# Early weight loads and a three-step norm pipeline in a transformer layer on eight cores

**Trace summary.** The page is one execution under the profiler, slowest core; times in us unless marked ns, Lnnn a source line. Parts: engine busy times, 40 slices in busy tenths (PEclk is TensorE's granted clock), DMA queues, the critical chain, the costliest instruction groups (busy, mean ns, idle before and its releaser), DMA issues.

```text
span 1422.9 us, 13993 instructions; the slowest of 8 cores (1408.3 to 1422.9 us)
## 1 busy us (share of the span) xinstructions
PE 1132.5 (80%) x5286; PEld 480.9 (34%) x5286; DVE 712.0 (50%) x751; ACT 496.9 (35%) x737; POOL 275.3 (19%) x226
## 2 busy tenths in 40 slices
PE   0422679579999995679999827839999999999996
PEld 0122253222222222234444313314444444444442
DVE  0276415346899984823333208711275248239248
ACT  0155449477888882322222104411101110110110
POOL 1066339580000000021110004431100100110000
PEclk9755799788999997879999959959999999999998
DMA  8643210205232201055252090073711630540314
GB/s 181 118 139 114 29 31 1 30 17 95 42 70 37 37 1 29 0 53 52 27 52 26 27 269 1 0 89 30 89 16 15 80 32 1 67 45 1 30 42 195
DMA packets 108117, 78.65 MB, mean 55 GB/s; under 512 B 77714, under 2 KB 95378, under 8 KB 107922
## 3 DMA queue, kind: packets, MB, share of 16 engines
q0 software_dynamic: 97392, 43.88, 25.6%
q1 hardware_dynamic: 10658, 33.88, 7.1%
HBM read 113.24 MB, written 8.39 MB: 85 GB/s over the span
## 4 chain that ended last, share of the span: by engine, by line
PE 62%; issue 11%; DMA 9%; DVE 8%; POOL 5%; ACT 5%; POOLq 0%; DVEq 0%; ACTq 0%
PE psall L867 22%; PE psall L764 14%; PE psall L890 8%; PE psall L616 4%; DMA mwr<-mod_w 3%; PE psall L569 3%; POOL t L459 2%; DMA wo<-w_out 2%; PE psall L477 2%; PE psall L322 2%; PE psall L574 2%; PE psall L679 2%; DVE rden L624 2%; ACT pT L577 2%; DVE tmpd L893 1%
## 5 line engine op out<-in xcount | busy, mean ns | idle before, releaser
L867 PE MATMUL psall<-h2T,wu 128*128 128x512 bf16 x1408 | 307.2, 381 | 17.8 <-DMA wu<-w_up 17.8
L867 PEld LDWEIGHTS psall<-h2T,wu 128*128 128x128 bf16 x1408 | 138.4, 98 | 185.9 <-DMA wu<-w_up 18.1
L871 DVE TENSOR_TENSOR actT<-psall,sil 128x512 bf16<-128x512 f32 x88 | 60.8, 692 | 254.8 <-PE psall L867 254.6
L870 ACT ACTIVATE sil<-psall 128x512 f32<-128x512 f32 x88 | 52.5, 597 | 384.9 <-PE psall L867 336.2
L577 ACT ACTIVATE pT<-psall 128x1024 bf16<-128x1024 f32 x160 | 159.4, 1024 | 39.6 <-PE psall L574 28.4
L624 DVE RECIPROCAL rden<-psall 64x512 f32<-64x512 f32 x43 | 144.3, 3355 | 25.3 <-PE psall L616 24.5
L890 PE MATMUL psall<-wd,actT 128*128 128x512 bf16 x704 | 152.6, 379 | 0.0
L229 POOL DMA_DIRECT2D wu<-w_up x44 | 38.6, 881 | 357.3 <-PE psall L867 356.8
L890 PEld LDWEIGHTS psall<-wd,actT 128*128 128x128 bf16 x704 | 68.8, 98 | 83.1
L893 DVE TENSOR_TENSOR tmpd<-psall,g2rep 128x512 f32<-128x512 f32 x128 | 88.1, 688 | 10.2 <-PE psall L890 4.0
L477 PE MATMUL psall<-hT,wring 128*128 128x512 bf16 (+1 forms) x336 | 79.9, 388 | 15.5 <-DMA wring<-w_in_p 15.5
(11 more groups left out here) (132 smaller groups left out, 1408.8 us busy)
## 6 DMA issues: line engine op xcount, KB each, us to landing
mwr<-mod_w POOLq DMA_DIRECT2D x12, 1024.0 KB, 11.0
wu<-w_up POOLq DMA_DIRECT2D x44, 256.0 KB, 5.4
xblk<-xext SPq DMA_DIRECT2D x18, 512.0 KB, 3.9
xacc<-xext SPq DMA_DIRECT2D x16, 512.0 KB, 22.1
out<-xacc SPq DMA_DIRECT2D x16, 512.0 KB, 2.6
mbr<-modb_rep SPq DMA_DIRECT2D x12, 256.0 KB, 6.0
wd<-w_down POOLq DMA_DIRECT2D x2, 1536.0 KB, 13.4
wd<-w_down POOLq DMA_DIRECT2D x2, 1280.0 KB, 11.7
```

What stands on the lines that cost most here:

```text
L867: T.op("pe", lambda e, k=k, ab=ab: e.matmul(ps[bs + ab][:], lhsT=wu[us][:, ab, k, :], rhs=h2T[:, k, cc * 512:(cc + 1) * 512], start=(k == ...
L871: T.op("dve", lambda e: e.tensor_tensor(out=actT[:, fi, cc * 512:(cc + 1) * 512], in0=ps[bs + 1][:], in1=sl[:], op=ALU.mult), reads=[PS(bs ...
```

**Timings so far.**

| quantity | value |
|---|---|
| time, median of 3 runs | 1425.46 us (1424.92 to 1428.34) |
| profiled execution: time, span | 1424.41 us, 1422.9 us |
| spans of the cores | 1408.3 to 1422.9 us |
| busy PE, DVE, ACT, POOL | 80%, 50%, 35%, 19% |
| A0, 67 to 143 us: granted clock | 0.52 |
| A1, 143 to 314 us; B, to 545 us | |
| AP, to 610 us; C1, to 814 us | |
| before the first projection of C2, 814 to 844 us | TensorE idle, DMA share 0.99, 237 GB/s |
| C2, 844 to 937 us | PE busy 67.73 us, DVE 65.33, ACT 38.66, POOL 38.00 |
| before the first matmul of D, 937 to 952 us | PE busy 0.25 us |
| D, 952 to 1423 us | PE busy 458.39 us |
| one residual add in C2 (DVE, L827) | 1.23 us |
| rotary product from PSUM (DVE, L453), with GpSimd at work beside it | 0.75 us |
| loads: wpl, wd, wu, one block of xacc | 1024, 1536, 256, 512 KB |

**Task.**

```python
h = modulate(rms_norm(x, norm1_g), sh1, sc1)
proj = h @ w_in                       # q | k | v | pool_in | gate logits
q = rope(rms_norm(heads(proj_q), q_norm_g)); k = rope(rms_norm(heads(proj_k), k_norm_g))
attn = window_attention(q, k, v, kc, vc, sink)       # band of +-128 tokens, and 256 context keys
a = attn @ w_attn_proj
p = multiscale_pool(pool_in, pool_w, pool_scale) @ w_pool_proj
ga, gp = split(sigmoid(gate_logits + gate_b))
x = x + g1 * ((ga * a + gp * p) @ w_out)
h = modulate(rms_norm(x, norm2_g), sh2, sc2)
u, b = split(h @ w_up)
x = x + g2 * ((silu(u) * b) @ w_down)
```

**Change tried.** Buffers are placed anew so that weights of a later stage have room of their own. wpl (pooling projection) is loaded at the start of B and not of AP; the first two sets of C1's weights at the start of AP; wo at the start of C1; the first feed-forward weights (wd0, wu0) at the start of C2. In A0 there are four xblk and four htok buffers for three and two, and the transpose is recorded one step later. In C2 the scale and shift of block it-2 is recorded ahead of the projection of block it, and the transpose is that of block it-3. One addition of the rotary embedding goes from GpSimd to VectorE.

```diff
@@ -279,8 +279,8 @@
     A1rep = at(OM + 18432, [128, D], F32, "A1rep")
     B1rep = at(OM + 22528, [128, D], F32, "B1rep")
     sqscr = at(OM + 26624, [128, D], BF16, "sqscr")
-    htok = [at(OM + 28672 + i * 2048, [128, D], BF16, "htok%d" % i) for i in range(2)]
-    xblk = [at(OX + i * 4096, [128, D], F32, "xblk%d" % i) for i in range(3)]
+    htok = [at(OX + 28672 + i * 2048, [128, D], BF16, "htok%d" % i) for i in range(4)]
+    xblk = [at(OX + i * 4096, [128, D], F32, "xblk%d" % i) for i in range(3)] + [at(OX + 36864, [128, D], F32, "xblk3")]
     modtmp = [at(OX + 12288 + i * 2048, [128, 512], F32, "modtmp%d" % i) for i in range(2)]
     cA1 = at(OX + 20480, [128, D], F32, "cA1")
     cB1 = at(OX + 24576, [128, D], F32, "cB1")
@@ -393,25 +393,25 @@
 
     def a0_s1(bi):
         src, Ar, Br, dstT, c0, dk = a0[bi]
-        xs = bi % 3
+        xs = bi % 4
         norm_block(src, xblk[xs][:], ("xblk", xs), "xblk%d" % xs, bi, Ar, Br, dstT, c0, dk, None, None, None, sqscr)
 
     def a0_s2(bi):
         src, Ar, Br, dstT, c0, dk = a0[bi]
-        xs = bi % 3
-        norm_mod(xblk[xs][:], [("xblk", xs)], xblk[xs][:], ("xblk", xs), bi, Ar, Br, htok[bi % 2], ("htok", bi % 2))
+        xs = bi % 4
+        norm_mod(xblk[xs][:], [("xblk", xs)], xblk[xs][:], ("xblk", xs), bi, Ar, Br, htok[bi % 4], ("htok", bi % 4))
 
     def a0_s3(bi):
         src, Ar, Br, dstT, c0, dk = a0[bi]
-        norm_tp(dstT, c0, dk, htok[bi % 2], ("htok", bi % 2), 4 + bi % 2)
-
-    for it in range(len(a0) + 2):
+        norm_tp(dstT, c0, dk, htok[bi % 4], ("htok", bi % 4), 4 + bi % 2)
+
+    for it in range(len(a0) + 3):
         if it < len(a0):
             a0_s1(it)
         if 0 <= it - 1 < len(a0):
             a0_s2(it - 1)
-        if 0 <= it - 2 < len(a0):
-            a0_s3(it - 2)
+        if 0 <= it - 3 < len(a0):
+            a0_s3(it - 3)
     T.barrier()
     if "hT" in dump_aps:
         dump("hT", hT[:], None)
@@ -456,7 +456,7 @@
                 T.op("dve", lambda e: e.scalar_tensor_tensor(out=sc["t2"][:, :n], in0=ps[ab + 1][:, :n], scalar=gcol[:, gci + 1:gci + 2],
                                                              in1=snT[:, t0:t0 + n], op0=ALU.mult, op1=ALU.mult),
                      reads=[PS(ab + 1), ("gcol",), ("ropet",)], writes=[(sck, "t2")])
-                T.op("pool", lambda e: e.tensor_tensor(out=sc["t1"][:, :n], in0=sc["t1"][:, :n], in1=sc["t2"][:, :n], op=ALU.add),
+                T.op("dve", lambda e: e.tensor_tensor(out=sc["t1"][:, :n], in0=sc["t1"][:, :n], in1=sc["t2"][:, :n], op=ALU.add),
                      reads=[(sck, "t1"), (sck, "t2")], writes=[(sck, "t1")])
                 T.op("pool", lambda e: e.tensor_tensor(out=dst, in0=sc["t1"][:, :n], in1=sc["sroot"][:, :n], op=ALU.mult),
                      reads=[(sck, "t1"), (sck, "sroot")], writes=dkeys)
@@ -535,6 +535,8 @@
     if stop_after == "A1":
         return finish()
 
+    wpl = at(OW + 27648, [128, 8, 512], BF16, "wpl")
+    dma_in("pool", wpl[:], wview(w_in, 0, 8, QW + 2 * KVW, 512), ("wpl",), "wpl")
     NPP = 10
     pT = [at(OM + i * 2048, [128, 2, 512], BF16, "pT%d" % i) for i in range(NPP)]
     rden = [at(OM + 20480 + i * 2048, [128, 512], F32, "rden%d" % i) for i in range(4)]
@@ -663,13 +665,26 @@
         return finish()
 
     pmT = at(OP, [128, 4, TOWN], BF16, "pmT")
-    wpl = at(OW, [128, 8, 512], BF16, "wpl")
-    ubuf = at(OW + 8192, [128, TEXT], F32, "ubuf")
-    sa = at(OW + 17408, [128, TEXT], F32, "sa")
-    sbb = at(OW + 26624, [128, TEXT], F32, "sbb")
+    c1w = []
+    for s in range(2):
+        o = OX + 32768 + s * 7168
+        c1w.append(dict(ga=at(o, [128, 8, 128], BF16, "wga%d" % s), gp=at(o + 2048, [128, 8, 128], BF16, "wgp%d" % s),
+                        wa=at(o + 4096, [128, 8, 128], BF16, "wa%d" % s), wp=at(o + 6144, [128, 4, 128], BF16, "wp%d" % s)))
+
+    def c1_load(j):
+        s_ = j % 2
+        cw = c1w[s_]
+        dma_in("pool", cw["ga"][:], wview(w_in, 0, 8, 2048 + j * 128, 128), ("c1w", s_, 0), "c1w%d_0" % s_)
+        dma_in("pool", cw["gp"][:], wview(w_in, 0, 8, 3072 + j * 128, 128), ("c1w", s_, 1), "c1w%d_1" % s_)
+        dma_in("pool", cw["wa"][:], wview(w_attn, 0, 8, j * 128, 128), ("c1w", s_, 2), "c1w%d_2" % s_)
+        dma_in("pool", cw["wp"][:], wview(w_pool, 0, 4, j * 128, 128), ("c1w", s_, 3), "c1w%d_3" % s_)
+
+    c1_load(0)
+    c1_load(1)
+    ubuf = at(OW, [128, TEXT], F32, "ubuf")
+    sa = at(OW + 9216, [128, TEXT], F32, "sa")
+    sbb = at(OW + 18432, [128, TEXT], F32, "sbb")
     diff = [at(OM + i * 4096, [128, TOWN], BF16, "diff%d" % i) for i in range(2)]
-    dma_in("pool", wpl[:], wview(w_in, 0, 8, QW + 2 * KVW, 512), ("wpl",), "wpl")
-
     ubufs = [ubuf, at(OM + 8192, [128, TEXT], F32, "ubuf2")]
 
     def ap_proj(gi, ci, t0, n):
@@ -743,15 +758,12 @@
         return finish()
 
     mergedT = at(OM, [128, 8, TOWN], BF16, "mergedT")
-    c1w = []
-    for s in range(2):
-        o = OW + s * 7168
-        c1w.append(dict(ga=at(o, [128, 8, 128], BF16, "wga%d" % s), gp=at(o + 2048, [128, 8, 128], BF16, "wgp%d" % s),
-                        wa=at(o + 4096, [128, 8, 128], BF16, "wa%d" % s), wp=at(o + 6144, [128, 4, 128], BF16, "wp%d" % s)))
-    sig = [dict(ga=at(OW + 14336 + s * 4096, [128, 512], F32, "sga%d" % s), gp=at(OW + 16384 + s * 4096, [128, 512], F32, "sgp%d" % s))
+    sig = [dict(ga=at(OW + 16384 + s * 4096, [128, 512], F32, "sga%d" % s), gp=at(OW + 18432 + s * 4096, [128, 512], F32, "sgp%d" % s))
            for s in range(2)]
-    tt_ = [dict(t1=at(OW + 22528 + s * 4096, [128, 512], F32, "ct1%d" % s), t2=at(OW + 24576 + s * 4096, [128, 512], F32, "ct2%d" % s))
+    tt_ = [dict(t1=at(OW + 24576 + s * 4096, [128, 512], F32, "ct1%d" % s), t2=at(OW + 26624 + s * 4096, [128, 512], F32, "ct2%d" % s))
            for s in range(2)]
+    wo = at(OW, [128, 8, D], BF16, "wo")
+    dma_in("pool", wo[:], wview(w_out, 0, 8, 0, D), ("wo",), "wo")
     def c1_unit(j, cc, un, s, cw):
         bs = 4 * (un % 2)
         sg = sig[un % 2]
@@ -782,10 +794,8 @@
     def c1_tile(j):
         s = j % 2
         cw = c1w[s]
-        dma_in("pool", cw["ga"][:], wview(w_in, 0, 8, 2048 + j * 128, 128), ("c1w", s, 0), "c1w%d_0" % s)
-        dma_in("pool", cw["gp"][:], wview(w_in, 0, 8, 3072 + j * 128, 128), ("c1w", s, 1), "c1w%d_1" % s)
-        dma_in("pool", cw["wa"][:], wview(w_attn, 0, 8, j * 128, 128), ("c1w", s, 2), "c1w%d_2" % s)
-        dma_in("pool", cw["wp"][:], wview(w_pool, 0, 4, j * 128, 128), ("c1w", s, 3), "c1w%d_3" % s)
+        if j >= 2:
+            c1_load(j)
         for cc in range(4):
             c1_unit(j, cc, j * 4 + cc, s, cw)
 
@@ -797,16 +807,17 @@
     if stop_after == "C1":
         return finish()
 
-    wo = at(OP, [128, 8, D], BF16, "wo")
-    tmp = [at(OW + i * 4096, [128, D], F32, "tmp%d" % i) for i in range(2)]
-    sq2 = at(OW + 8192, [128, D], BF16, "sq2")
-    htok2 = [at(OW + 10240 + i * 2048, [128, D], BF16, "htk2%d" % i) for i in range(2)]
-    dma_in("pool", wo[:], wview(w_out, 0, 8, 0, D), ("wo",), "wo")
+    tmp = [at(OW + 16384 + i * 4096, [128, D], F32, "tmp%d" % i) for i in range(3)]
+    sq2 = at(OW + 28672, [128, D], BF16, "sq2")
+    htok2 = [at(OW + 30720 + i * 2048, [128, D], BF16, "htk2%d" % i) for i in range(3)]
+    wd = [at(OP, [128, 6, D], BF16, "wd0"), at(OW + 20480, [128, 6, D], BF16, "wd1")]
+    wu = [at(OH + 32768, [128, 2, 8, 128], BF16, "wu0"), at(OW, [128, 2, 8, 128], BF16, "wu1"), at(OW + 4096, [128, 2, 8, 128], BF16, "wu2")]
+    dma_in("pool", wd[0][:, 0:FPASS[0][1], :], w_down[0:FPASS[0][1] * 128, :].rearrange("(f p) n -> p f n", p=128), ("wd", 0), "wd0")
+    dma_in("pool", wu[0][:, 0, :, :], wview(w_up, 0, 8, 0, 128), ("wu", 0, 0), "wu0_0")
+    dma_in("pool", wu[0][:, 1, :, :], wview(w_up, 0, 8, DFF, 128), ("wu", 0, 1), "wu0_1")
     for blk in range(16):
         xk = ("xacc", blk)
         dma_in("sp", xacc[:, blk, :], xext[128 + blk * 128:256 + blk * 128, :], xk, "xin%d" % blk)
-    tmp.append(at(OW + 14336, [128, D], F32, "tmp2"))
-    htok2.append(at(OW + 18432, [128, D], BF16, "htk22"))
 
     def c2_s1(blk):
         xk = ("xacc", blk)
@@ -834,13 +845,13 @@
     def c2_s3(blk):
         norm_tp(h2T, blk * 128, ("h2T", blk), htok2[blk % 3], ("htk2", blk % 3), 6 + blk % 2)
 
-    for it in range(16 + 2):
+    for it in range(16 + 3):
+        if 0 <= it - 2 < 16:
+            c2_s2(it - 2)
         if it < 16:
             c2_s1(it)
-        if 0 <= it - 1 < 16:
-            c2_s2(it - 1)
-        if 0 <= it - 2 < 16:
-            c2_s3(it - 2)
+        if 0 <= it - 3 < 16:
+            c2_s3(it - 3)
     T.barrier()
     if "xmid" in dump_aps:
         dump("xmid", xacc[:], None)
@@ -850,11 +861,9 @@
         return finish()
 
     actT = at(OM, [128, 6, TOWN], BF16, "actT")
-    wu = [at(OW + i * 4096, [128, 2, 8, 128], BF16, "wu%d" % i) for i in range(3)]
-    sil = [at(OW + 12288 + i * 2048, [128, 512], F32, "sil%d" % i) for i in range(2)]
```

(14 more changed lines are left out.)

**Outcome.** Faster: a run takes 4.4% less time than it did.

The changed kernel takes 1363.52 us (median of 9 executions, beside 1426.04 us for the kernel before on the same chip); the ratio is 0.956, with a 95% interval of 0.9548 to 0.9572. The profiled execution has a span of 1361.3 us on its slowest core, 61.6 us less than before; its cores take 1349.8 to 1361.3 us. Medians are of all executions, but ratios and intervals leave out those in which the cores of one die had a lower granted clock, which leaves one execution of the run with the early loads alone (in its three others the cores of the undisturbed die took at most 1365.7 to 1366.3 us).

The account below looks back on a forecast made before the run. Bound by whole-core weight waits behind barriers, GpSimd in query tiles, and VectorE and GpSimd taking turns in both norm stages. Sum: 1425 - 60 (loads) + 5 (debts) - 7 (rotary addition) = 1363 us, range 1350 to 1378.

Parts of the forecast that it names:

- four weight loads: In the chain of waits: loads of 8.8, 6.1, 30.9 and 14.2 us, issued a stage earlier, expected gone, 60 us together.
- two debts: Costs set against the early loads: about 3 us at the start of C2, 2 us in B.
- The debt in attention: In B: wpl goes ahead of the first modulation chunk, and TensorE may wait 2 us for it.
- The gain around the output projection: At C2 and D: loads of 30.9 and 14.2 us gone, first residual block behind the barrier costing about 3 us.
- The rotary addition: In A1's query tiles: half of GpSimd's work goes to VectorE, ScalarE then sets the pace, 7 us saved.
- The deeper norm pipelines: In A0 and C2: should bring nothing; 3.5 us a block in A0 at any depth, 4.9 us in C2.
- the 11 us that the prediction left open: In C2: up to 11 us more gained if the norm stages exclude less than thought.
- The way to a slower kernel: C2 waiting 31 us, B 10, rotary steps in turn (3.4 us for 2.6, 42 times): about 1440 us; slower, chance 0.02.

**Why the prediction was right, and where two of its terms were not.**

**The main cause: four weight loads that TensorE used to wait for after barriers now land during the stage before.** With the early loads alone, and both norm stages and the rotary embedding as before, the kernel took 1367.8 us (one execution) against 1425.9: 58 of the 62 us. In the chain of waits of the kernel before, these loads stood with 8.8, 6.1, 30.9 and 14.2 us, 60 us together; none of them is in the chain after. The prediction read the 60 us from those rows, and subtracted two debts (3 us at the start of the output projection, 2 us in the attention stage).

**The debt in attention was mis-sized: 7.7 us, where 2 were forecast.** The load of the pooling weights went into GpSimd's queue ahead of the first modulation chunk, 1 MB each. The chunk landed 19.4 us after its issue, and TensorE stood still for 4.73 us for it. The wait had a second price: the low clock with which the stage begins (granted 0.50, 1.2 GHz) lasted longer. The eight matmuls of the chunk took 3.57 us at 0.50, and those behind them ran at 0.51 for 6 us more. With the pooling load issued after the third chunk, nothing else changed, the eight matmuls took 1.93 us at 0.96, the attention stage 229.8 us for 238.0, and the kernel 1354.4 us. The prediction had the mechanism but took only a short wait for it, and no clock. On the slowest core the early load of the pooling weights, as placed, thus paid for 8.8 us with 7.7; other cores waited 1.0 to 5.5 us. The Trainium skill, DMA: Bandwidth & Descriptors, section Two DMAs through the same engine are not ordered, says that descriptors within one queue of one DMA engine start in order but are pipelined. The trace agrees as far as it shows landings: the pooling weights landed 15.4 us after their issue, and the chunk, issued 1.3 us behind them, 19.4 us after its own, where it took 13.3 us when it went first.

**The gain around the output projection was mis-sized the other way: 48.4 us, where 42 were forecast** (30.9 + 14.2 - 3, from the end of the gate stage to the first feed-forward matmul: 138.0 us before, 89.6 after). The forecast let the first residual block cost 3 us beside the early feed-forward loads; VectorE waited 0.7 us for it. VectorE's first product, behind eight matmuls, came 1.9 us after the first matmul and not 3.5. TensorE had been at work until 1.7 us earlier and its granted clock was 1.00 in these first microseconds (2.4 GHz); before, it had been idle for over 30 us and the clock was 0.54 (1.2 GHz). The rows are from the kernel before, then from the kernel after:

```profile
848.20 0.69 DVE L822 TENSOR_TENSOR tmp<-psall,g1rep 128x512 f32<-128x512 f32 x1 [35.48 <-PE psall L819]
...
802.73 0.69 DVE L833 TENSOR_TENSOR tmp<-psall,g1rep 128x512 f32<-128x512 f32 x1 [2.17 <-PE psall L830]
...
805.87 1.23 DVE L838 TENSOR_TENSOR xacc<-xacc,tmp 128x1024 f32<-128x1024 f32 x1 [0.72 <-DMA xacc<-xext]
```

The first matmuls are at 844.71 and 800.81 us. And the new order of the output projection gave 1.3 to 2.2 us, by single profiles of two runs with the old order (90.9 and 91.8 us for 89.6). Together these make 5 to 6 us of the 6.4. The two errors nearly cancel, which is why the sum came out within 1 us: that was luck, and the sum was better than its terms.

**The rotary addition was right in size.** The prediction gave 7 us to moving it from GpSimd to VectorE, with ScalarE as the new pace. Adding that move to the early loads brought the projection stage from 170.3 to 164.3 us. In the kernel after, GpSimd's product waits mostly for ScalarE (75 us of its idle time in the query tiles), and 16 query tiles, in 44 us, cost ScalarE 36.81 us, TensorE 36.87, VectorE 36.09 and GpSimd 20.13: only GpSimd has much room left. The chain of waits moved from GpSimd (62% of it in the query tiles before, 2.5% after) to ScalarE (44%) and TensorE (37%), so that ScalarE alone sets the pace is not shown. VectorE's addition was taken at 0.6 us without a row, and took 0.87 on average; the room in VectorE was enough for it.

**The deeper norm pipelines brought nothing in the first norm stage, and for the forecast reason.** The claim was that VectorE's scaling ends only after GpSimd's shift lets go, so that a block costs 2.35 + 1.1 = 3.5 us at any depth. With four buffers for three and two, a block still took 3.50 us: the scaling started earlier, took 3.30 us for the 2.31 of before (means over the stage), and ended 1.08 us after the shift. What settles it is the run that took one of the two SBUF operands away: with the scale vector in PSUM the scaling took 1.28 us beside GpSimd, the stage 56 us for 74, and the kernel about 1346 us for 1363.5. The Trainium skill, SBUF — State Buffer, section Who interferes with whom, states that a VectorE instruction with two SBUF inputs contends with a GpSimd instruction that reads SBUF, and that one with at most one SBUF input, outside the modes in which it uses two ports, does not; the trace agrees, 3.30 against 1.28 us. For the second norm stage the claim holds in its main point: the residual add took 2.01 us beside the shift, for 1.23 alone, and the pace only went from 5.0 to 4.9 us a block (the prediction read 4.9 for it before), so the 11 us that the prediction left open for it did not come.

**The way to a slower kernel did not open.** It needed the residual loads to keep the output projection waiting for 31 us (0.7 measured), attention to wait 10 us (4.7), and the rotary steps of VectorE to run in turn with GpSimd. Of those only the addition, with two operands in SBUF, was slowed: 0.69 us alone, up to 0.97 beside GpSimd. The two steps that read PSUM kept their 0.74 us.

Left open: whether the scale vector of the second norm stage in PSUM would help as much. It was not tried; in the kernel's text two of its eight PSUM banks are free there, but the residual add would still read two operands from SBUF.

**What to carry to other kernels.**

A weight load in the chain behind a barrier is worth its row: give it room of its own and issue it a stage earlier, but behind every load on the same queue that is needed sooner; here one line in the wrong place took back 8 of 60 us. Before deepening a pipeline, look whether an instruction grows longer beside another engine's: if the two exclude each other, as here, depth only moves the wait into the instruction; here an operand in PSUM removed it. After a change, check terms against stages and not only the sum, since errors of 6 us in both directions gave a forecast within 1 us.

**What the hardware showed that was not expected.**

A wait of TensorE of 4.7 us in attention cost 8.2 us (238.0 against 229.8), since the chunk's matmuls behind it took 3.57 us and not 1.93 and the next pairs 0.54 and not 0.32: it ran at 1.2 GHz before the wait (granted clock 0.51 from 308 to 322 us) and for 6 us behind the chunk (0.51 from 333 to 339 us), and then at 2.4 GHz (1.00 from 339 to 345 us). Where TensorE did not wait for the chunk, it ran at the low clock until there too (0.50 from 309 to 325.8 us), but the chunk's matmuls had 0.96 and the pairs came at 0.32 us right behind it.

A blocked VectorE instruction ends 1.08 us after GpSimd's, though it takes 1.28 us (scaling) or 1.23 us (residual add) alone. In the first norm stage the two engines thus cost 3.50 us a block and not 2.35 + 1.28 = 3.63.

With the scale vector read from PSUM the scaling takes 1283 ns, as long as with both operands in SBUF and GpSimd idle (1.28 us): in this instruction the PSUM operand costs nothing.
